# Stick-breaking weights times values: values stationary on two 64-column strips, output transposed back

## The chip, the cores and the metric

The kernel runs on one core of a Trainium2 chip. The metric is the device time of one execution in microseconds (us); times of engines below are from one profiled execution. Engines are called PE (TensorE; PEld is its weight load), DVE (VectorE), ACT (ScalarE), POOL (GpSimd) and SP (SyncE, which here only issues DMAs).

## What is computed

One step of a two-layer encoder. Each layer projects 1024 prompt rows and 8 x 16 sample rows, runs two attention branches, merges them and adds the result to x. The branch that the change touches is stick-breaking attention, for 8 heads of 64 dimensions:

```python
def sb_attn_block(q, k, v, q_pos, k_pos):
    z = jnp.einsum('bqhd,bkhd->bhqk', q, k).astype(jnp.float32) * (HEAD_DIM ** -0.5)
    mask = k_pos[None, :] < q_pos[:, None]
    log_fail = jnp.where(mask, jax.nn.log_sigmoid(-z), 0.0)
    after = lax.cumsum(log_fail, axis=3, reverse=True) - log_fail
    a = jnp.where(mask, jnp.exp(jax.nn.log_sigmoid(z) + after), 0.0)
    return jnp.einsum('bhqk,bkhd->bqhd', a.astype(v.dtype), v)
```

The last line is the product in question: weights `a` (queries x keys) times values `v` (keys x 64). The prompt is done in query blocks of 128 rows; block b needs keys 0 to 128(b+1).

## The kernel before

A layer has three phases: projection (`phase_project`), attention (`phase_attention`) and merge (`phase_merge`); a final norm closes. The change is in attention.

Attention runs a loop over h, four iterations a layer, eight in all. One iteration handles one differential-attention head (query blocks n = 0 to 7), two stick-breaking heads side by side (n = 8 to 15, query block n - 8) and, woven into these, four sample items i (two streams for each branch) with their cached keys and values. The order of all this is one list, `STEPS`, which `attention_steps` writes out ahead of time; every engine walks through the same list and does its share of each step, so the list sets the order on PE, DVE, ACT and SP alike. Function `merged` spreads several lists over each other evenly.

For a stick-breaking block n the steps are these. `scores` (PE) and `functions` (ACT) make sigmoids; `weights` (DVE) runs a scan and a multiplication for each of the two heads. `prob_t` transposes the weights on PE, four 128 x 128 blocks at a time, into PSUM tile `tr`, and they are copied to `wt`. `values` (PE, L795) multiplies: for each head u and key block j the transposed weights (128 x 128) are the stationary operand and 64 columns of values move; the sums land in `ov`, queries on partitions, one head in columns 0 to 63 and the other in 64 to 127. `out` (DVE, L1004) copies `ov` to the staging tile `o_st`, and SP stores it. All of this is fp32, and an fp32 product is run by PE as two matmul instructions.

Transposes of every kind (keys of the sample caches, `key_t`; weights, `prob_t`; sample weights, `c_prob_t`) go through one numbered series of rounds. Round r uses bank r % 2 of `tr` and is copied out by ACT if r is even, by DVE if r is odd (`COPIER`). PE may write a bank again when its last round is copied (`bank_free`). L718 are the transposes on PE, L880 the copies by ACT, L948 the copies by DVE.

The sample items share the engines: `c_scores` (L759, PE, four strips of 32 columns), `c_chunk` (L1018 to L1024, DVE: a small copy, a scan over 512 and a multiplication), `c_max` and `c_exp` (L922, ACT), `c_values` (L821, PE, four strips of 32 columns), `c_out` (DVE L1039 or L1041, then PE L832, then DVE L1045). The two lines of the list that the change adds to are in the loop over n: `probs` is the list of the block's transposes of weights, and it is merged with the sample's transposes or values in some blocks. In block n the product of block n - 1 has been put (`values`, `out`) ahead of `probs`.

Of the kernel before, what the change touches and what calls it, by code (L numbers as in the profile page):

```python
# [15 lines left out]
P = 128  # L16
# [7 lines left out]
NP_T = SEQ // P  # L24
# [373 lines left out]
ITEMS = 2 * NP_T  # L398
# [6 lines left out]
def attention_steps():  # L405

    steps, r = [], 0  # L410

    def add(*step):
        steps.append(step)

    def rounds(kind, *what):
        nonlocal r
        add(kind, *what, r)
        r += 1

# [12 lines left out]
    def sample_probs(i):  # L432
        return [(rounds, "c_prob_t", i, j) for j in range(KT // 4, -1, -1)]

    def sample_values(i):
        return [(add, "c_values", i, s) for s in range(NPIECE)]

    def scores(n, m):
        add("scores", n, m)
        if n < NP_T:  # L440
            add("max", n, m)

    def values(n):
# [12 lines left out]
    for n in range(ITEMS):  # L456
        i, q = n // 4, n % 4
        s = NPIECE - 1 - q
        keys = [(rounds, "key_t", i, s, c) for c in range(NC)]
        if q == 0:  # L460

            keys.insert(1, (rounds, "new_key_t", i))
        if n == NP_T - 1:
            merged(slice_in(1))
        work = [(add, "weights", n)]
        if n + 1 < ITEMS:
            work += [(scores, n + 1, 0), (add, "functions", n + 1, 0), (scores, n + 1, 1), (add, "functions", n + 1, 1)]
        work += [(add,) + step for step in scan_next]
        if q == 1 and 1 <= i <= 2:
            work.append((add, "c_max", i - 1))  # L470
        if n:
            work.append((values, n - 1))
        merged(keys, work)
        if q == 0:
            add("c_queries", i)
            chunk(i, NEW)
        if q == 1 and 1 <= i <= 2:
            add("c_exp", i - 1)
        probs = [(rounds, "prob_t", n, u, j) for u in range(1 if n < NP_T else 2) for j in range((n % NP_T + 4) // 4)]
        if i and q == 2:  # L480
            merged(sample_probs(i - 1), probs)
        elif i and q == 3:
            merged(sample_values(i - 1), probs)
            add("c_out", i - 1)
        else:
            merged(probs)
        scan_next = []
        if q == 0:
            scan_next.append(("c_chunk", i, NEW))
        chunk(i, s)  # L490
        scan_next.append(("c_chunk", i, s))
    for step in scan_next:
        add(*step)
    merged(sample_probs(CITEMS - 1), [(values, ITEMS - 1)])
    merged(sample_values(CITEMS - 1))
    add("c_out", CITEMS - 1)
    return steps, r


def phase_attention(nc, l, dram, const):  # L500
# [9 lines left out]
    with scope:  # L510
# [14 lines left out]
        wt = sbuf("B_wt", [P, 2, SEQ])  # L525
        stats = [sbuf(f"B_stats{p}", [P, 8]) for p in range(2)]
        o_st = sbuf("B_o_st", [P, 4, P])

        k_in = [sbuf(f"B_k{s}", [P, PIECE, BLK]) for s in range(4)]
        v_in = [sbuf(f"B_v{s}", [P, PIECE, BLK]) for s in range(4)]  # L530
# [28 lines left out]
        last_key = {s[1:3]: s[-1] for s in STEPS if s[0] == "key_t"}  # L559
        last_slice = {s[1]: s[-1] for s in STEPS if s[0] == "slice_t"}  # L560
        last_prob = {s[1]: s[-1] for s in STEPS if s[0] == "prob_t"}
        last_cprob = {s[1]: s[-1] for s in STEPS if s[0] == "c_prob_t"}
        SBC = 2 * CHUNKS
        NCH = CITEMS * CHUNKS
# [21 lines left out]
        def copied_one(eng, h, r):  # L586
            n = NTH[r] + 1 if r >= 0 else NTH[r] + 1 - COPIES[COPIER[r % ROUNDS]]
            eng.wait_ge(F[COPIER[r % ROUNDS]], h * COPIES[COPIER[r % ROUNDS]] + n)
# [10 lines left out]
        with nc.Block() as block:  # L599

            @block.sync
            def _(sp):
# [30 lines left out]
                def body(h, last):  # L633
                    for step in STEPS:
# [11 lines left out]
                        elif kind == "c_values":  # L646
                            i, s = step[1:]
                            if not (last and i == CITEMS - 1):
                                sp.wait_ge(S["c_v_used"], h * (CITEMS * NPIECE) + (i * NPIECE + s + 1))
                                load_value_piece(*of(h, i + 1), s)  # L650
                                if s == NPIECE - 1:
                                    sp.wait_ge(S["c_pv"], h * CITEMS + (i + 1))
                                    load_new(*of(h, i + 1), v_new, "v", S["vn_in"])
                        elif kind == "scores" and step[1:] == (0, 0):

                            turned(sp, h, last_slice[0])
                            load_queries_keys(h, 1)
                            sp.wait_ge(S["pv_done"], h * ITEMS)
                            load_slice(h, nat_v[1], dram["v_sb"][l], v_nat_sems[1])
                        elif kind == "scores" and step[1:] == (NP_T, 0) and not last:  # L660
                            turned(sp, h, last_slice[1])
                            load_queries_keys(h + 1, 0)
                        elif kind == "out":
                            n = step[1]
                            dst = dram["o_da" if n < NP_T else "o_sb"]
                            qb = n % NP_T
                            cols = bass.ds(h * P - P, P)
                            sp.wait_ge(S["o_ready"], h * ITEMS + (n + 1))
                            sp.dma_start(dst[qb * P:(qb + 1) * P, cols], o_st[:, n % 4, :]).then_inc(S[f"ost{n % 4}"], 16)
                            if n == NP_T - 1 and not last:  # L670

                                sp.wait_ge(S["pv_done"], h * ITEMS + NP_T)
                                load_slice(h + 1, nat_v[0], dram["v_da"][l], v_nat_sems[0])
                        elif kind == "c_out":
                            i = step[1]
                            row = bass.ds((h * 2 - 2 + i % 2) * DEC_SEQ + SEQ, DEC_SEQ)
                            sp.wait_ge(S["c_o_ready"], h * CITEMS + (i + 1))
                            for c in (1, 2, 3, 0):
                                sp.dma_start(dram["o_da" if i < 2 else "o_sb"][row, c * P:(c + 1) * P],
                                             co_st[c * DEC_SEQ:(c + 1) * DEC_SEQ, i % 2, :]).then_inc(S[f"cost{i % 2}"], 16)  # L680
# [19 lines left out]
            def _(pe):  # L700
# [8 lines left out]
                with pe.Fori(1, NC + 1) as h:  # L709
# [12 lines left out]
                    for step in STEPS:  # L722
# [61 lines left out]
                        elif kind == "values":  # L784
# [4 lines left out]
                            pe.wait_ge(S["o_ready"], h * ITEMS + n)  # L789
                            if qb == 0:  # L790
                                pe.wait_ge(v_nat_sems[a], h * 16 + 16)
                            for u in range(a + 1):
                                cols = slice(0, P) if a == 0 else slice(u * HD, (u + 1) * HD)
                                for j in range(qb + 1):
                                    last = nc.tensor.matmul(ov[:, cols], wt[:, u, j * P:(j + 1) * P], nat_v[a][:, j, cols],  # L795
                                                            start=(j == 0), stop=(j == qb))
                            last.then_inc(S["pv_done"], 1)
                        elif kind == "c_prob_t":
                            _, i, j, r = step
                            if j == KT // 4:  # L800
# [34 lines left out]
            def copy_round(eng, copy, h, step):  # L835
# [23 lines left out]
                elif kind == "prob_t":  # L859
# [2 lines left out]
                    turned(eng, h, r)  # L862
                    w = (min(4 * j + 4, n % NP_T + 1) - 4 * j) * P
                    copy(wt[:, u, 4 * j * P:4 * j * P + w], tr[:, r % 2, 0:w])
                elif kind == "c_prob_t":
                    _, i, j, r = step
                    eng.wait_ge(S["c_pv"], h * CITEMS + i)
# [58 lines left out]
            def _(dve):  # L926
# [16 lines left out]
                with dve.Fori(1, NC + 1) as h:  # L943
# [8 lines left out]
                    for step in STEPS:  # L952
# [43 lines left out]
                        elif kind == "out":  # L996
                            n = step[1]
                            dve.wait_ge(S["pv_done"], h * ITEMS + (n + 1))

                            dve.wait_ge(S[f"ost{n % 4}"], h * (4 * ITEMS) + 16 * (n // 4))  # L1000
                            if n < NP_T:
                                ins = nc.vector.tensor_scalar(o_st[:, n % 4, :], ov[:, 0:P], stats[n % 2][:, 4:5], None, ALU.mult)
                            else:
                                ins = nc.vector.tensor_copy(o_st[:, n % 4, :], ov[:, 0:P])  # L1004
                            ins.then_inc(S["o_ready"], 1)
                        elif kind == "c_chunk" and step[1] >= 2:
                            _, i, ch = step
# [484 lines left out]
```

## Time and profile before

| | |
|---|---|
| time, median of 3 runs (range) | 3617.23 us (3616.64 to 3622.75) |
| span of the profiled execution | 3607.5 us |
| PE busy | 3153.7 us, 87% |
| DVE busy | 1565.5 us, 43% |
| ACT busy | 1003.8 us, 28% |
| granted TensorE clock, mean | 0.923 of 2.4 GHz |
| the product in question, 64 columns moving (L795) | 1152 instructions, PE busy 155.8 us |

The span runs from the first to the last instruction of the profiled execution; the time includes what lies around it. A timeline row gives the start, the time until the last of its instructions has ended, the engine, line, operation and operands, the count and, in brackets, the idle time of the engine ahead of it and what ended it. Matmul instructions are pipelined, so one instruction lasts longer than the distance to the next. The granted clock has two levels here, 1.2 and 2.4 GHz, shown as 0.5 and 1.0; means lie between.

### The profile page before, as it was taken

How to read it: one execution, taken by the hardware profiler on the slowest of the kernel's cores; microseconds unless marked ns; L12 is line 12 of the kernel's file. 1: busy time of each engine (PE TensorE's matmuls, PEld its weight loads, DVE VectorE, ACT ScalarE, POOL GpSimd, SP SyncE). 2: the span in 40 equal slices, each digit the busy share in tenths (PEclk: the TensorE clock that was granted, in tenths of full speed). 3: DMA queues.
4: the chain of work that ended last, by engine and by line, in shares of the span. 5: the costliest groups of instructions: out<-in, count | busy, mean ns of one | idle time of the engine just before them, and what ended most of it. 6: DMA issues, size and time to landing. Idle time of an engine off the chain costs nothing. (4 is left out here: it accounts for less than half of the span.)

```text
span 3607.5 us, 52841 instructions
## 1 busy us (share of the span) xinstructions
PE 3153.7 (87%) x19664; PEld 2367.0 (66%) x19664; DVE 1565.5 (43%) x2399; ACT 1003.8 (28%) x1751; POOL 0.2 (0%) x4
## 2 busy tenths in 40 slices
PE   6999999788888888869889999988888888886896
PEld 4888888455565555658678888875555555555685
DVE  4522200454564555655263121005645547355643
ACT  3001111343433434321030011114424344342211
POOL 0000000000000000000000000000000000000000
PEclk9999999888988889979989999999889899898898
DMA  4322221655554554354242222117455544552534
GB/s 170 137 96 93 81 87 47 219 197 175 166 170 147 195 181 145 122 194 140 94 147 100 94 93 96 73 69 242 166 176 179 198 162 150 177 180 92 191 129 162
DMA packets 288645, 516.62 MB, mean 143 GB/s; under 512 B 19040, under 2 KB 89824, under 8 KB 282208
## 3 DMA queue, kind: packets, MB, share of 16 engines
q1 hardware_dynamic: 288432, 513.72, 41.2%
q8 instruction: 140, 2.29, 0.3%
q14 instruction: 73, 0.60, 0.1%
HBM read 433.43 MB, written 84.93 MB: 144 GB/s over the span
## 5 line engine op out<-in xcount | busy, mean ns | idle before, releaser
L185 PE MATMUL A_acc<-A_w_hi,A_ht_hi 128*128 128x512 f32 x1728 | 676.2, 391 | 5.9 <-DVE A_w_lo L326 5.9
L185 PE MATMUL A_acc<-A_w_hi,A_ht_lo 128*128 128x512 f32 x1728 | 674.5, 390 | 0.0
L185 PE MATMUL A_acc<-A_w_lo,A_ht_hi 128*128 128x512 f32 x1728 | 674.3, 390 | 0.0
L185 PEld LDWEIGHTS A_acc<-A_w_hi,A_ht_hi 128*128 128x128 f32 x1728 | 325.7, 189 | 73.9 <-issue 6.6
L718 PE MATMUL B_tr<-ident,B_k 128*128 128x128 f32 x2048 | 335.8, 301 | 43.4 <-DVE B_ckt L948 27.3
L185 PEld LDWEIGHTS A_acc<-A_w_hi,A_ht_lo 128*128 128x128 f32 x1728 | 325.6, 188 | 68.2
L185 PEld LDWEIGHTS A_acc<-A_w_lo,A_ht_hi 128*128 128x128 f32 x1728 | 325.9, 189 | 67.3
L774 PE MATMUL B_sc<-B_kt,B_qt 64*128 64x512 f32 (+3 forms) x768 | 343.2, 556 | 7.7 <-DVE B_kt L948 7.7
L718 PEld LDWEIGHTS B_tr<-ident,B_k 128*128 128x128 f32 x2048 | 240.7, 152 | 162.4 <-issue 59.5
L948 DVE COPY B_ckt<-B_tr 128x512 f32<-128x512 f32 x272 | 186.8, 687 | 138.7 <-PE B_tr L718 138.1
L795 PE MATMUL B_ov<-B_nat_v,B_wt 128*128 128x64 f32 (+1 forms) x1728 | 231.1, 290 | 0.0
L718 PE MATMUL B_tr<-ident,B_ew 128*128 128x128 f32 x864 | 152.6, 297 | 83.6 <-DVE B_ckt L948 60.7
L795 PEld LDWEIGHTS B_ov<-B_nat_v,B_wt 128*128 128x128 f32 x1728 | 224.6, 209 | 0.0
L231 ACT ACTIVATE A_w_hi<-A_w_raw 128x2048 fp32r<-128x2048 f32 x48 | 89.4, 1908 | 467.4 <-PE A_acc L185 462.6
L774 PEld LDWEIGHTS B_sc<-B_kt,B_qt 64*128 64x128 f32 x768 | 133.0, 201 | 125.4 <-issue 123.6
L326 DVE TENSOR_TENSOR A_w_lo<-A_w_raw,A_w_hi 128x2048 fp32r<-128x2048 f32 x48 | 107.9, 2288 | 195.0 <-ACT A_w_hi L231 194.9
L373 DVE COPY A_stage<-A_acc 128x512 f32<-128x512 f32 x72 | 49.7, 691 | 295.6 <-PE A_acc L185 265.9
L759 PE MATMUL B_csc<-B_ckt,B_qzc 128*32 128x512 f32 x1024 | 157.8, 691 | 20.6 <-DVE B_co_st L1045 12.7
L718 PEld LDWEIGHTS B_tr<-ident,B_ew 128*128 128x128 f32 x864 | 98.6, 148 | 116.3 <-issue 59.3
L993 DVE TENSOR_TENSOR_SCAN B_surv<-B_fun 128x255 f32<-128x255 f32 (+7 forms) x128 | 172.3, 1346 | 0.0
L967 DVE TENSOR_REDUCE B_stats<-B_sc 128x1 f32<-128x256 f32 (+7 forms) x128 | 97.0, 758 | 159.4 <-PE B_sc L776 159.4
L880 ACT ACTIVATE B_ckt<-B_tr 128x512 f32<-128x512 f32 x240 | 143.6, 598 | 71.4 <-PE B_tr L718 70.8
(140 smaller groups left out, 3611.5 us busy)
## 6 DMA issues: line engine op xcount, KB each, us to landing
B_k<-in_cache_da_k SPq DMA_DIRECT2D x64, 1024.0 KB, 5.3
B_v<-in_cache_da_v SPq DMA_DIRECT2D x64, 1024.0 KB, 9.6
B_k<-in_cache_sb_k SPq DMA_DIRECT2D x64, 1024.0 KB, 5.3
B_v<-in_cache_sb_v SPq DMA_DIRECT2D x64, 1024.0 KB, 9.6
A_w_raw<-in_w_in SPq DMA_DIRECT2D x48, 1024.0 KB, 5.5
tmp_gates<-A_stage SPq DMA_DIRECT2D x72, 256.0 KB, 2.0
D_gate<-tmp_gates SPq DMA_DIRECT2D x72, 256.0 KB, 3.8
D_w_raw<-in_w_merge SPq DMA_DIRECT2D x32, 512.0 KB, 6.0
```

The costliest lines, as they stand in the source:

```text
L185: last = nc.tensor.matmul(acc[:, i % RING, :], h[:, k, t * P:(t + 1) * P], w[:, b, k, :], start=(n == 0), stop=(n == 3 * KC - 1))
L231: nc.scalar.activation(w_hi[:, blk_buf(blk), half * HALF:(half + 1) * HALF, :], w_raw[:, half, :].rearrange("p (k c) -> p k c", k=HALF), A ...
L326: nc.vector.tensor_tensor(w_lo[:, b, half * HALF:(half + 1) * HALF, :], w_raw[:, half, :].rearrange("p (k c) -> p k c", k=HALF), w_hi[:, b ...
L373: nc.vector.tensor_copy(stage[:, i % RING, :], acc[:, i % RING, :]).then_inc(S["psum_free"], 1)
L718: last = nc.tensor.transpose(tr[:, r % 2, j * P:(j + 1) * P], block_, ident[:, :])
L759: last = nc.tensor.matmul(csc[32 * c:32 * c + 32, 0:w], qzc[:, c, :], keys[:, c, :], start=True, stop=not masked)
L774: nc.tensor.matmul(sc[:, m, c:e], qkt[0][m * HD:(m + 1) * HD, qb * P:(qb + 1) * P], qkt[1][m * HD:(m + 1) * HD, c:e], start=True, stop=(e ...
L795: last = nc.tensor.matmul(ov[:, cols], wt[:, u, j * P:(j + 1) * P], nat_v[a][:, j, cols], start=(j == 0), stop=(j == qb))
L880: nc.scalar.activation(dst, src, ACT.Copy, scale=1.0 if scale is None else scale).then_inc(S["f_a"], 1)
L948: nc.vector.tensor_copy(dst, src).then_inc(S["f_v"], 1)
L967: nc.vector.tensor_reduce(out=stats[n % 2][:, m:m + 1], in_=sc[:, m, 0:(n + 1) * P], axis=AX.X, op=ALU.min)\
L993: step_(nc.vector.tensor_tensor_scan(out_, in_, in_, 1.0, ALU.mult, ALU.bypass))
```

## The change

For the stick-breaking blocks the operands of the product are swapped: 64 columns of values (one head) are the stationary operand, and the 128 transposed weight columns (queries) move. The output then has dimensions on partitions: one head in partitions 0 to 63 of `ov`, the other in 64 to 127, each on its own 64 columns of the array. The two heads now alternate inside the loop over key blocks. Since the output is transposed, DVE copies it to a new tile `o_t` (two buffers), a new round `out_t` transposes it on PE, the round's copier writes `o_st`, and SP stores it from there. In the list, `out_t` of block n - 1 stands behind the first `prob_t` of block n; that of block 15 stands ahead of the last `c_out`. This makes 140 rounds of 132. The differential blocks are as before.

```diff
         probs = [(rounds, "prob_t", n, u, j) for u in range(1 if n < NP_T else 2) for j in range((n % NP_T + 4) // 4)]
+        if n > NP_T:
+            probs.insert(1, (rounds, "out_t", n - 1))
...
     merged(sample_values(CITEMS - 1))
+    rounds("out_t", ITEMS - 1)
     add("c_out", CITEMS - 1)
...
+        o_t = sbuf("B_o_t", [P, 2, P])
...
-                            for u in range(a + 1):
-                                cols = slice(0, P) if a == 0 else slice(u * HD, (u + 1) * HD)
-                                for j in range(qb + 1):
-                                    last = nc.tensor.matmul(ov[:, cols], wt[:, u, j * P:(j + 1) * P], nat_v[a][:, j, cols],
-                                                            start=(j == 0), stop=(j == qb))
+                            for j in range(qb + 1):
+                                first, end = j == 0, j == qb
+                                if a == 0:
+                                    last = nc.tensor.matmul(ov[:, 0:P], wt[:, 0, j * P:(j + 1) * P], nat_v[0][:, j, :], start=first, stop=end)
+                                else:
+                                    for u in range(2):
+                                        rows = slice(u * HD, (u + 1) * HD)
+                                        last = nc.tensor.matmul(ov[rows, 0:P], nat_v[1][:, j, rows], wt[:, u, j * P:(j + 1) * P],
+                                                                start=first, stop=end)
                             last.then_inc(S["pv_done"], 1)
+                        elif kind == "out_t":
+                            _, n, r = step
+                            bank_free(r)
+                            pe.wait_ge(S["o_ready"], h * ITEMS + (n + 1))
+                            transpose_round(r, [o_t[:, n % 2, :]])
...
+                elif kind == "out_t":
+                    _, n, r = step
+                    eng.wait_ge(S[f"ost{n % 4}"], h * (4 * ITEMS) + 16 * (n // 4))
+                    turned(eng, h, r)
+                    copy(o_st[:, n % 4, :], tr[:, r % 2, 0:P])
...
                             else:
-                                ins = nc.vector.tensor_copy(o_st[:, n % 4, :], ov[:, 0:P])
+
+                                turned(dve, h, out_round[n - 2] if n >= NP_T + 2 else out_round[n - 2 + NP_T] - ROUNDS)
+                                ins = nc.vector.tensor_copy(o_t[:, n % 2, :], ov[:, 0:P])
```

SP waits for the copy of the round instead of `out` before it stores.

Where instructions stand, at three places of an iteration. (`B_ew` are weights, `B_probs` sample weights, `B_o_t` the new tile; a row is a group of equal instructions that follow each other, and an fp32 product counts once here.) First PE in block 9, from the product of block 8 to the sample scores, before:

```order
L795 MATMUL B_ov<-B_nat_v1,B_wt 128x64 x2
L588 REGISTER_ALU
L718 MATMUL B_tr<-ident,B_ew1 128x128 x4
L753 REGISTER_ALU
L759 MATMUL B_csc<-B_ckt1,B_qzc 32x512 x4
```

and after:

```order
L807 MATMUL B_ov<-B_wt,B_nat_v1 64x128 x2
L593 REGISTER_ALU
L726 MATMUL B_tr<-ident,B_ew1 128x128 x2
L813 REGISTER_ALU
L726 MATMUL B_tr<-ident,B_o_t 128x128
L593 REGISTER_ALU
L726 MATMUL B_tr<-ident,B_ew1 128x128 x2
L761 REGISTER_ALU
L767 MATMUL B_csc<-B_ckt1,B_qzc 32x512 x4
```

The four transposes of weights were two rounds, the first in ACT's bank, the second in DVE's; the new one stands between them in DVE's bank, and the second round of weights takes the bank of the first. Next PE in block 15, from the product of block 14, before:

```order
L795 MATMUL B_ov<-B_nat_v1,B_wt 128x64 x14
L816 REGISTER_ALU
L821 MATMUL B_csc<-B_v0,B_pt 32x128 x16
L781 REGISTER_ALU
L718 MATMUL B_tr<-ident,B_ew1 128x128 x4
L821 MATMUL B_csc<-B_v1,B_pt 32x128 x16
```

and after:

```order
L807 MATMUL B_ov<-B_wt,B_nat_v1 64x128 x14
L789 REGISTER_ALU
L726 MATMUL B_tr<-ident,B_ew1 128x128 x4
L833 REGISTER_ALU
L838 MATMUL B_csc<-B_v0,B_pt 32x128 x16
L593 REGISTER_ALU
L813 REGISTER_ALU
L726 MATMUL B_tr<-ident,B_o_t 128x128
L838 MATMUL B_csc<-B_v1,B_pt 32x128 x16
```

The first burst of sample values stood ahead of the block's first transposes and now stands behind them, and the new transpose is between two bursts. Last DVE in block 11, from the copy of block 10's product to the sample output, before:

```order
L1004 COPY B_o_st<-B_ov 128x128
L584 REGISTER_ALU
L948 COPY B_wt<-B_tr 128x512
L1034 REGISTER_ALU
L1035 RECIPROCAL B_cstats1<-B_cstats1 128x1
L76 REGISTER_ALU
L1036 TENSOR_TENSOR B_cstats1<-B_cstats1,lam_row 128x1
L76 REGISTER_ALU
L1037 REGISTER_ALU
L1039 TENSOR_SCALAR B_osc<-B_csc,B_cstats1 128x128
```

and after:

```order
L1028 COPY B_o_t<-B_ov 128x128
L589 REGISTER_ALU
L970 COPY B_wt<-B_tr 128x512
L589 REGISTER_ALU
L970 COPY B_wt<-B_tr 128x512
L1058 REGISTER_ALU
L1059 RECIPROCAL B_cstats1<-B_cstats1 128x1
L76 REGISTER_ALU
L1060 TENSOR_TENSOR B_cstats1<-B_cstats1,lam_row 128x1
L76 REGISTER_ALU
L1061 REGISTER_ALU
L1063 TENSOR_SCALAR B_osc<-B_csc,B_cstats1 128x128
```

DVE has a second copy of weights ahead of the sample output; before, ACT had it.

## Rows read from the trace of the kernel before

**Rows 1.** The page, first line: span and number of instructions.

```profile
span 3607.5 us, 52841 instructions
```

**Rows 2.** PE's waits, 755 to 872 us: for whom, us, times, longest.

```profile
PE B_tr L718 <- DVE B_ckt L948: 8.4, 6, 4.6
```

**Rows 3.** Timeline of PE: bursts of values (L795) and of sample values (L821).

```profile
785.32 1.95 PE L821 MATMUL B_csc<-B_v,B_pt 128*32 128x128 f32 x64
...
824.26 2.79 PE L795 MATMUL B_ov<-B_nat_v,B_wt 128*128 128x64 f32 x24
826.89 0.27 PE L809 MATMUL B_tr<-ident,B_probs 128*16 128x128 f32 x1
...
835.54 3.24 PE L795 MATMUL B_ov<-B_nat_v,B_wt 128*128 128x64 f32 x28
...
838.71 1.08 PE L821 MATMUL B_csc<-B_v,B_pt 128*32 128x128 f32 x32
```

**Rows 4.** Timeline around block 9: exponential, PE's wait, ACT's copy.

```profile
760.30 2.02 ACT L922 ACTIVATE B_probs<-B_probs,B_cstats 128x2064 f32<-128x2064 f32 x1 [3.52 <-DVE B_cstats L1029]
...
761.01 0.66 PE L718 MATMUL B_tr<-ident,B_ew 128*128 128x128 f32 x2 [4.56 <-DVE B_ckt L948]
761.61 1.94 PE L759 MATMUL B_csc<-B_ckt,B_qzc 128*32 128x512 f32 x8
...
762.32 0.36 ACT L880 ACTIVATE B_wt<-B_tr 128x256 f32<-128x256 f32 x1
```

**Rows 5.** Timeline around block 10: DVE's sample chunk, ACT's key copy, next sample scores.

```profile
768.51 0.14 DVE L1018 COPY B_csurv<-B_csurv 128x1 f32<-128x1 f32 x1
...
770.10 0.69 DVE L1024 TENSOR_TENSOR B_probs<-B_csurv,B_csig 128x512 f32<-128x512 f32 x1
...
771.28 0.60 ACT L880 ACTIVATE B_ckt<-B_tr 128x512 f32<-128x512 f32 x1
...
778.03 1.06 PE L759 MATMUL B_csc<-B_ckt,B_qzc 128*32 128x512 f32 x8
```

**Rows 6.** Timeline at the end of block 11: DVE's copy, last prob round, sample output.

```profile
787.90 0.69 DVE L948 COPY B_wt<-B_tr 128x512 f32<-128x512 f32 x1 [1.11 <-PE B_tr L718]
...
790.03 0.66 PE L718 MATMUL B_tr<-ident,B_ew 128*128 128x128 f32 x4
790.16 0.35 DVE L1039 TENSOR_SCALAR B_osc<-B_csc,B_cstats 128x128 f32<-128x128 f32 x1 [1.31 <-PE B_csc L826]
790.61 0.43 PE L832 MATMUL B_csc<-B_osc,pair_sum 128*64 128x128 f32 x2
```

**Rows 7.** Timeline in blocks 12 and 13: a wait of PE, a wait of DVE.

```profile
801.55 0.26 PE L759 MATMUL B_csc<-B_ckn,B_qzc 128*32 128x16 f32 x8 [0.92 <-DVE B_qzc L962]
...
814.65 0.29 DVE L1004 COPY B_o_st<-B_ov 128x128 f32<-128x128 f32 x1 [0.33 <-PE B_ov L795]
```

**Rows 8.** Timeline in blocks 14 and 15: copies by DVE and what PE starts.

```profile
823.03 0.69 DVE L948 COPY B_ckt<-B_tr 128x512 f32<-128x512 f32 x1
...
823.77 0.66 PE L718 MATMUL B_tr<-ident,B_k 128*128 128x128 f32 x4 [0.39 <-DVE B_ckt L948]
...
827.00 0.60 PE L718 MATMUL B_tr<-ident,B_probs 128*128 128x128 f32 x4
...
842.22 0.63 PE L718 MATMUL B_tr<-ident,B_ew 128*128 128x128 f32 x4 [2.43 <-DVE B_ckt L948]
...
844.19 0.28 DVE L1004 COPY B_o_st<-B_ov 128x128 f32<-128x128 f32 x1
...
847.34 0.66 PE L718 MATMUL B_tr<-ident,B_ew 128*128 128x128 f32 x4
...
847.92 0.43 PE L832 MATMUL B_csc<-B_osc,pair_sum 128*64 128x128 f32 x2
```

**Rows 9.** Windows, block 8's to block 10's values: stretch, length, busy times, PEclk, DMA.

```profile
755.67:783.94 28.27, 23.61 (x105) 14.13 (x104) 18.61 (x27) 14.54 (x24) 0.00 (x0) 0.70 0.24 80
...
2762.78:2787.09 24.31, 18.76 (x105) 10.97 (x104) 18.42 (x27) 14.43 (x24) 0.00 (x0) 0.86 0.29 93
```

More of the change, by code:

```diff
@@ L561, in phase_attention @@
         last_prob = {s[1]: s[-1] for s in STEPS if s[0] == "prob_t"}
+        out_round = {s[1]: s[-1] for s in STEPS if s[0] == "out_t"}
         last_cprob = {s[1]: s[-1] for s in STEPS if s[0] == "c_prob_t"}
@@ L662, in body @@
                             load_queries_keys(h + 1, 0)
-                        elif kind == "out":
+                        elif (kind == "out" and step[1] < NP_T) or kind == "out_t":
                             n = step[1]
@@ L667, in body @@
                             cols = bass.ds(h * P - P, P)
-                            sp.wait_ge(S["o_ready"], h * ITEMS + (n + 1))
+                            if n < NP_T:
+                                sp.wait_ge(S["o_ready"], h * ITEMS + (n + 1))
+                            else:
+                                copied_one(sp, h, out_round[n])
                             sp.dma_start(dst[qb * P:(qb + 1) * P, cols], o_st[:, n % 4, :]).then_inc(S[f"ost{n % 4}"], 16)
@@ L791, in _ @@
                                 pe.wait_ge(v_nat_sems[a], h * 16 + 16)
-                            for u in range(a + 1):
-                                cols = slice(0, P) if a == 0 else slice(u * HD, (u + 1) * HD)
-                                for j in range(qb + 1):
-                                    last = nc.tensor.matmul(ov[:, cols], wt[:, u, j * P:(j + 1) * P], nat_v[a][:, j, cols],
-                                                            start=(j == 0), stop=(j == qb))
-                            last.then_inc(S["pv_done"], 1)
+                            for j in range(qb + 1):
+                                first, end = j == 0, j == qb
+                                if a == 0:
+                                    last = nc.tensor.matmul(ov[:, 0:P], wt[:, 0, j * P:(j + 1) * P], nat_v[0][:, j, :], start=first, stop=end)
+                                else:
+                                    for u in range(2):
+                                        rows = slice(u * HD, (u + 1) * HD)
+                                        last = nc.tensor.matmul(ov[rows, 0:P], nat_v[1][:, j, rows], wt[:, u, j * P:(j + 1) * P],
+                                                                start=first, stop=end)
+                            last.then_inc(S["pv_done"], 1)
+                        elif kind == "out_t":
[3 more added lines that the diff above has]
+                            transpose_round(r, [o_t[:, n % 2, :]])
                         elif kind == "c_prob_t":
@@ L998, in _ @@
                             dve.wait_ge(S["pv_done"], h * ITEMS + (n + 1))
-                            dve.wait_ge(S[f"ost{n % 4}"], h * (4 * ITEMS) + 16 * (n // 4))
                             if n < NP_T:
+                                dve.wait_ge(S[f"ost{n % 4}"], h * (4 * ITEMS) + 16 * (n // 4))
                                 ins = nc.vector.tensor_scalar(o_st[:, n % 4, :], ov[:, 0:P], stats[n % 2][:, 4:5], None, ALU.mult)
                             else:
-                                ins = nc.vector.tensor_copy(o_st[:, n % 4, :], ov[:, 0:P])
+                                turned(dve, h, out_round[n - 2] if n >= NP_T + 2 else out_round[n - 2 + NP_T] - ROUNDS)
+                                ins = nc.vector.tensor_copy(o_t[:, n % 2, :], ov[:, 0:P])
                             ins.then_inc(S["o_ready"], 1)
```

## The prediction

> **What bounds the kernel now.** The first view is the page: the span is 3607.5 us [rows 1], and the three runs have a median of 3617.2 us, so 9.7 us lie around the span. The change touches one phase, attention, whose loop body runs 8 times (4 iterations in each of 2 layers, some 220 us each), and of a body the second half, query blocks 8 to 15. I read the iteration from 651.5 to 872.0 us; the others have the same order. The second view is PE's waits in that half: 8.4 us, in six waits, for copies by DVE out of the two transpose banks [rows 2]. So the half has two limits that take turns: PE's own work, and the loop "PE transposes into a bank, DVE or ACT empties it, PE may write it again", with DVE also carrying the scans. PE time saved in front of such a wait is worth nothing. The third view is the timeline around each block, which says which of the two it is, block by block.
>
> **What the swap saves.** Before, a key block of a query block costs 4 matmul instructions (two heads, two fp32 passes each). 24 of them take 2.79 us and 28 take 3.24 [rows 3]: 0.45 us for four. After, it is again 4 instructions, on two 64-column strips, 128 columns moving. That form is not in the trace; the nearest is the sample values, four 32-column strips with 128 columns moving: 64 instructions take 1.95 us, 32 take 1.08 [rows 3], so 32 cost 0.87 and four strips finish one pass each in 0.109. Two strips for two passes would be 0.22 us. Gain 0.23 us a key block if the strips run side by side; 0.01 if they take turns (4 x 0.109 = 0.44). I take the first, the row with strips. An iteration has 36 key blocks, all have 288: at most 66 us.
>
> **What it adds on PE.** Eight single transposes an iteration, 0.11 us each. And changes between whole array and strips: from 824.26 to the next burst at 826.89 the array stays whole (2.63 us for 24), from 835.54 to 838.71 it goes to strips (3.17 for 28); of the 0.54 between them 0.45 are the four instructions, so a change costs about 0.1 us [rows 3]. I count 16 more of them an iteration. The Trainium skill ("TensorEngine Tiling (Array Packing)", Key Properties) says that a change of tiling mode drains TensorE; the 0.1 us is what this trace shows of it, and the sum would be the same by either.
>
> **What it moves.** Each new transpose takes a round, so a bank and a copier (even rounds ACT, odd rounds DVE). It stands after the first prob round of the next query block. Two things follow. PE, at the new transpose, waits until DVE has copied out that block's product, and all prob rounds, sample transposes and strips behind it on PE wait too. And every later round changes its bank and copier, until the next insertion turns it back. Below, D is how much later than before PE runs after each block; all starts are those of before plus the D so far.
>
> Block 9: before, PE waits 4.56 us (until 761.01), transposes, and starts the sample scores at 761.61. Now the new transpose has that bank, and the second prob round needs the other one, which ACT empties only after its 2.02 us exponential: copy from 762.32 for 0.36 [rows 4], so 762.73, plus the same 0.60 gives 763.3. **D = 1.7.** The saving in block 8 ends in that wait.
>
> Block 10: DVE now copies the third key round, which ACT took at 771.28, and its sample chunk (768.51 to 770.79, 2.28 us) stands behind that: 773.0 + 0.69 + 2.28 = 776.0, output copy and a 16-row copy (now on DVE) to 776.6. Before that PE may not write the bank of the first prob round. 19 transposes are left, 2.1 us, with one turn of a DVE bank in them (0.7 to the copy, 0.69 in it, part of it covered) 3.5 in all: 780.1 against 778.03 [rows 5]. **D = 2.0.** The saving of block 9 lies ahead of this wait.
>
> Block 11: three key blocks give 0.7 back, the change into strips takes 0.1, the new transpose between two strip bursts costs 0.11 and two changes: D = 1.7. Then the last prob round belongs to DVE instead of ACT. It starts at 790.03 + 1.7, DVE's copy 0.7 later takes 0.69, and only then comes the sample output (read at 790.16, PE's use of it at 790.61, so 0.45): 793.6 against 790.61 [rows 6]. **D = 3.0.**
>
> Block 12: PE waits 0.92 us for DVE there [rows 7], so the saving of block 11 is lost; DVE has one 512-wide copy less ahead of it, the new transpose costs 0.1. **D = 2.5.**
>
> Block 13: the saving is 5 x 0.23 less two changes, 0.95. DVE waited only 0.33 us for that product (814.65) [rows 7], so its copy can come 0.33 earlier, and the new transpose and the prob rounds behind it wait for it. I take no change. **D = 2.5.**
>
> Block 14: the first key round's copy falls to DVE, which is in its scans until 823.03. The third key round then starts at 823.77, where before the fourth did. DVE copies that third round (824.5 to 825.2), then the 2.28 us chunk, output copy and 16-row copy: 828.1. Before that the second sample transpose may not start; it started at 827.00 [rows 8]. **D = 3.6**, and the saving of block 13 is gone.
>
> Block 15: prob round 0 waits for a DVE copy until 842.22 in either version, which swallows the saving of block 14. One strip burst ran ahead of this wait and now stands behind it: 0.87 + 0.1. Then the new transpose waits for DVE's output copy, 844.19 + 0.28 = 844.47, against PE's arrival at 843.75: 0.77, its own 0.11, a change 0.1. Then as in block 11 the last prob round is DVE's: 847.34 + 0.7 + 0.69 + 0.03 + 0.45 = 849.2 against 847.92 [rows 8]. **D = 6.85.** The last values, 8 key blocks, give 1.84 back less one change, and their own transpose costs 0.2: **5.3 us an iteration, 42 us for eight.**
>
> The Trainium skill ("TensorEngine Tiling (Array Packing)", Performance Considerations) warns that tiling speeds up TensorE but not the emptying of PSUM, and that this may become the limit. By that the 66 us stay on paper, which is what the blocks above say of this trace.
>
> **The clock.** In the stretch from block 8's values to block 10's the granted clock is 0.70 in this iteration and 0.86 in that at 2762.78, and the stretch takes 28.27 against 24.31 us [rows 9], with the same instructions (six of the eight are like the first, two like the second): 3.96 us for the time at the lower level (1.2 GHz). It follows the 4.56 us wait of block 9. The wait in block 15 grows from 2.43 us [rows 8] by the strips that no longer run ahead of it (1.0) and the saving of block 14 (1.4) to about 5. If it is followed by the same fall in six of eight iterations, as that of block 9 is, that is 24 us. Bounds: 0, and 10 us an iteration (both waits longer), 80 us. I take 24.
>
> Forecast: 42 + 24 = 66 us more; span 3607.5 + 66 = 3673, time 3617 + 66 = **3683 us**.
>
> **Rivals.** (a) Faster: the rounds are not late for PE. If DVE's output copies and the bank copies are done when PE comes, all of 66 us is gained less 64 transposes (7 us) and 128 changes (13): 46 us, 3571. It decides at the new transposes: PE must find the product copied. For it speaks that the copy is 0.28 us and issued early; against it that DVE stands in chunk and scans at five of the eight places. 10%. (b) The change doesn't do what it says, strips take turns: then the counted gains of block 11 (0.7) and the last values (1.8) go too, 2.5 us an iteration: 3703. The four strips of the sample values speak against it. 12%. (c) The clock does not react: 42 us, 3659; 20%. (d) The clock falls for longer at both waits: 3617 + 42 + 80 = 3739; 13%. (e) The delays are half of mine and the clock stays, so that the time ends within 0.2% or just above: 10%, half of it each.
>
> **How the numbers follow.** A measurement of this kernel can tell about 0.2% (7 us) from no change. The forecast itself has 35%. Slower: 35 + 12 + 20 + 13 + 5 = 85%; same 5%; faster 10%. The range leaves out (a) and most of (e) below and part of (d) above: 3630 to 3745.
>
> **What would show it.** In the profile after: values bursts of 0.22 us a key block (right) or 0.44; transposes of the new output tile that wait for DVE's copy, most in blocks 9, 13 and 15; PE's waits for DVE and ACT copies in that half well over 8.4 us; the sample output of blocks 11 and 15 later by more than 1 us; iterations longer by 5 us at equal clock. It is wrong if the iterations get shorter in spite of these waits, or if the copies' turns are hidden because PE is late for other reasons.

## The result and the profile after

| | before | after |
|---|---|---|
| time, median (range) | 3616.93 us (3588.51 to 3622.75) | 3675.95 us (3664.79 to 3688.6) |
| span of the profiled execution | 3607.5 us | 3674.0 us |
| granted TensorE clock, mean | 0.923 | 0.912 |

The change makes the kernel slower: ratio 1.0173 [1.0128, 1.0217], 59 us. The page of after and its groups by line (busy us, mean ns of one, idle us of the engine ahead of it):

```profile
span 3674.0 us, 53225 instructions
...
L807 PE MATMUL B_ov<-B_wt,B_nat_v 128*64 128x128 f32 x1152 | 90.4, 310 | 0.0
...
L726 PE MATMUL B_tr<-ident,B_o_t 128*128 128x128 f32 x64 | 22.8, 357 | 38.6 <-DVE B_o_t L1028 38.0
...
L849 PE MATMUL B_csc<-B_osc,pair_sum 128*64 128x128 f32 x64 | 13.9, 298 | 24.7 <-DVE B_osc L1065 12.5 <-DVE B_osc L1063 12.2
```

The product itself is quicker: PE is busy with it for 90.4 us where it was 155.8. Its bursts in the timeline of after, the counterpart of [rows 3]:

```profile
804.12 1.09 PE L807 MATMUL B_ov<-B_wt,B_nat_v 128*64 128x128 f32 x16
...
817.79 1.31 PE L807 MATMUL B_ov<-B_wt,B_nat_v 128*64 128x128 f32 x20
...
830.47 2.68 PE L807 MATMUL B_ov<-B_wt,B_nat_v 128*64 128x128 f32 x24
...
842.52 1.75 PE L807 MATMUL B_ov<-B_wt,B_nat_v 128*64 128x128 f32 x28
```

Four instructions more (one key block) take 0.22 us more: 16, 20 and 28 in 1.09, 1.31 and 1.75 us. The two strips run side by side. The burst of 24 ran at the lower clock and took 2.68 us. So the time is lost elsewhere. Block 9, the counterpart of [rows 4]:

```profile
761.26 0.28 DVE L1028 COPY B_o_t<-B_ov 128x128 f32<-128x128 f32 x1
...
761.59 0.47 PE L726 MATMUL B_tr<-ident,B_o_t 128*128 128x128 f32 x1 [4.55 <-DVE B_o_t L1028]
763.21 0.69 PE L726 MATMUL B_tr<-ident,B_ew 128*128 128x128 f32 x2 [1.14 <-ACT B_wt L902]
763.83 1.94 PE L767 MATMUL B_csc<-B_ckt,B_qzc 128*32 128x512 f32 x8
```

The old wait (4.56, now 4.55 us) is there under another name, and behind it a new one of 1.14 us, for ACT's copy of the first round of weights. Blocks 10 to 13 ([rows 5 to 7]):

```profile
776.83 0.52 PE L726 MATMUL B_tr<-ident,B_ew 128*128 128x128 f32 x3 [1.05 <-DVE B_pt L970]
...
794.44 0.43 PE L849 MATMUL B_csc<-B_osc,pair_sum 128*64 128x128 f32 x2 [1.52 <-DVE B_osc L1063]
...
806.78 0.26 PE L767 MATMUL B_csc<-B_ckn,B_qzc 128*32 128x16 f32 x8 [1.57 <-DVE B_qzc L984]
...
819.76 0.33 PE L726 MATMUL B_tr<-ident,B_o_t 128*128 128x128 f32 x1
820.61 1.35 PE L726 MATMUL B_tr<-ident,B_ew 128*128 128x128 f32 x8 [0.52 <-ACT B_wt L902]
```

Blocks 14 and 15 ([rows 8]):

```profile
828.99 1.56 PE L726 MATMUL B_tr<-ident,B_k 128*128 128x128 f32 x8 [0.65 <-DVE B_ckt L970]
...
849.10 1.08 PE L726 MATMUL B_tr<-ident,B_ew 128*128 128x128 f32 x4 [4.84 <-DVE B_ckt L970]
...
851.99 0.48 PE L726 MATMUL B_tr<-ident,B_o_t 128*128 128x128 f32 x1
...
859.03 0.43 PE L849 MATMUL B_csc<-B_osc,pair_sum 128*64 128x128 f32 x2 [0.98 <-DVE B_osc L1065]
```

In this iteration the new transpose waits for DVE's copy of the product in block 9 only; in 10 to 15 no idle time stands at it. Over the eight iterations it waits in all eight in block 9 (4.55 us each) and in four in block 13 (0.17 to 1.07 us). The sample outputs of blocks 11 and 15 wait 1.52 and 0.98 us behind DVE's copy of weights. PE's waits over the four iterations of the first layer (for whom; us, times, longest), before:

```profile
PE B_tr L718 <- DVE B_ckt L948: 44.0, 40, 4.6
...
PE B_tr L718 <- DVE B_pt L948: 5.5, 17, 0.4
...
PE B_csc L832 <- DVE B_osc L1041: 1.7, 4, 0.4
```

and after:

```profile
PE B_tr L726 <- DVE B_ckt L970: 35.1, 32, 4.8
...
PE B_tr L726 <- DVE B_o_t L1028: 18.4, 5, 4.5
...
PE B_tr L726 <- DVE B_pt L970: 13.2, 25, 1.6
...
PE B_csc L849 <- DVE B_osc L1065: 6.2, 8, 1.0
PE B_csc L849 <- DVE B_osc L1063: 6.1, 4, 1.5
```

The waits put down to DVE's copies of cached keys (`B_ckt`) have 9 us less and those for the product's copy 18 us more. The 18 are the exchange in block 9 (four times 4.5); of what left `B_ckt` there, 9.6 us come back in block 15, whose wait is 4.84 us for 2.43. New are the waits for copies of sample weights (+7.7) and for sample outputs (+10.6).

The last view is windows, from one start of sample scores on PE to the next: length, busy times of PE, PEld, DVE, ACT and POOL, granted clock (the first number behind POOL's). Before, blocks 9 to 10, 13 to 14, 14 to 15, and from block 15's sample output to the next:

```profile
761.61:778.03 16.42, 16.32 (x62) 9.77 (x62) 8.73 (x14) 8.05 (x15) 0.00 (x0) 0.57 0.22 72
...
816.46:832.17 15.71, 14.35 (x90) 9.36 (x89) 12.29 (x15) 8.38 (x13) 0.00 (x0) 1.00 0.27 87
832.17:848.91 16.74, 13.41 (x208) 10.35 (x207) 12.78 (x16) 3.86 (x7) 0.00 (x0) 1.00 0.36 117
...
847.92:865.16 17.24, 12.95 (x197) 10.70 (x196) 4.56 (x9) 2.88 (x5) 0.00 (x0) 0.90 0.72 257
```

and after:

```profile
763.83:780.35 16.52, 14.68 (x64) 7.91 (x63) 6.72 (x13) 7.48 (x13) 0.00 (x0) 0.67 0.21 68
...
821.89:839.06 17.17, 15.23 (x91) 9.62 (x91) 12.47 (x16) 8.40 (x13) 0.00 (x0) 0.90 0.24 86
839.06:860.02 20.96, 14.24 (x209) 10.11 (x209) 13.37 (x17) 3.54 (x7) 0.00 (x0) 0.84 0.47 151
...
859.03:876.54 17.51, 12.99 (x197) 9.65 (x197) 4.48 (x9) 2.55 (x5) 0.00 (x0) 0.71 0.54 188
```

The clock falls in more places than before: in blocks 14 and 15, and, in this iteration, further in the last values (the tail), whose product is cheaper now and which still take as long.

### The profile page after: what moved, and what is told of

It reads as the page before. It is cut to its first block and busy times, and to the rows that moved or that the text cites. A ratio compares the mean times of both kernels' runs of the same rounds, so it can differ in the third digit from the quotient of the medians.

```text
span 3674.0 us, 53225 instructions
## 1 busy us (share of the span) xinstructions
PE 3147.6 (86%) x19728; PEld 2311.5 (63%) x19728; DVE 1575.5 (43%) x2431; ACT 1011.2 (28%) x1783; POOL 0.2 (0%) x4
## 5 line engine op out<-in xcount | busy, mean ns | idle before, releaser
L726 PE MATMUL B_tr<-ident,B_k 128*128 128x128 f32 x2048 | 347.2, 310 | 44.6 <-DVE B_ckt L970 27.0
L726 PEld LDWEIGHTS B_tr<-ident,B_k 128*128 128x128 f32 x2048 | 250.9, 157 | 167.2 <-issue 77.3
L970 DVE COPY B_ckt<-B_tr 128x512 f32<-128x512 f32 x256 | 176.0, 688 | 191.5 <-PE B_tr L726 191.0
L767 PE MATMUL B_csc<-B_ckt,B_qzc 128*32 128x512 f32 x1024 | 167.7, 731 | 21.3 <-DVE B_co_st L1069 12.6
L902 ACT ACTIVATE B_ckt<-B_tr 128x512 f32<-128x512 f32 x256 | 153.1, 598 | 82.4 <-PE B_tr L726 82.3
L970 DVE COPY B_wt<-B_tr 128x512 f32<-128x512 f32 (+3 forms) x136 | 73.7, 542 | 154.3 <-PE B_tr L726 154.3
L838 PE MATMUL B_csc<-B_v,B_pt 128*32 128x128 f32 x4096 | 139.5, 289 | 0.0
```

The costliest lines, as they stand in the source:

```text
L726: last = nc.tensor.transpose(tr[:, r % 2, j * P:(j + 1) * P], block_, ident[:, :])
L767: last = nc.tensor.matmul(csc[32 * c:32 * c + 32, 0:w], qzc[:, c, :], keys[:, c, :], start=True, stop=not masked)
L838: last = nc.tensor.matmul(csc[32 * c:32 * c + 32, 0:P], pt[:, j, 32 * c:32 * c + 32], v_in[s][:, j % PIECE, c * P:(c + 1) * P], start=(j = ...
L902: nc.scalar.activation(dst, src, ACT.Copy, scale=1.0 if scale is None else scale).then_inc(S["f_a"], 1)
L970: nc.vector.tensor_copy(dst, src).then_inc(S["f_v"], 1)
```

## The experiments

All were timed beside the kernel before (medians 3608 to 3609 us). The change itself was timed beside 3617, so a difference between a run and the change can be off by some 8 us. The edits are shown abridged; what only follows from them (semaphores, stores) is left out. First the two halves of the change.

**e1_swap_only**: before, with the swapped product, but no transpose back (the output stays transposed, so that part of the computation is left out).

```diff
-   last = matmul(ov[:, cols], wt[:, u, keys_j], nat_v[a][:, j, cols])
+   last = matmul(ov[rows, 0:P], nat_v[1][:, j, rows], wt[:, u, keys_j])
```

> The swap alone: the product on two 64-column strips as in the change, but no new round; DVE copies ov straight to o_st, so the heads' outputs of the stick-breaking branch are stored untransposed (that part of the computation is left out). Theory (the rounds cost, the swap pays, most of its 66 us of PE time ends in waits): faster than before, by the 2.5 us an iteration that blocks 11 and 15 keep and a little in other blocks, 20 to 30 us, so 3587 to 3597 us. Rival 1 (the saving is all on the path and the rounds cost over 100): 3560 or less. Rival 2 (the strips themselves cost, by changes of mode or by a lower clock): 3617 or more.

Measured 3573.74 us, 0.9906 [0.9879, 0.9932]: 35 us gained of the 66 that PE saves, more than the 20 to 30 expected. The stretch up to block 9's sample scores is not shortened at all (35.85 us in both): the saving ends in a wait there, as expected.

**e2_rounds_only**: after, with the product of before; the rounds and the transposes back are as in after, so the output comes out transposed.

```diff
-   last = matmul(ov[rows, 0:P], nat_v[1][:, j, rows], wt[:, u, keys_j])
+   last = matmul(ov[:, cols], wt[:, u, keys_j], nat_v[a][:, j, cols])
```

> The rounds alone: product as before (weights stationary), but its copy goes to o_t, is transposed in the new rounds and stored from there (so these outputs come out transposed, wrongly placed). Theory: the cost of the rounds without the swap's gain, the change plus 20 to 30 us: 3695 to 3710. Rival 1 (saving all on the path): the change plus 50 or more, 3726 and up. Rival 2 (the strips cost): 3640 or less.

Measured 3733.36 us, 1.0336 [1.0306, 1.0365]. The rounds alone cost 124 us, and the swap takes 57 of it back. That is the range of the first rival (3726 and up), not of the theory: beside the rounds the swap is worth more than alone (35 in e1). In the profiled executions 30 us each of it lie in block 12 and in the last values; in e2 seven of eight stretches up to block 12's sample scores run at a clock of 0.52 to 0.63.

**e3_late**: after, with the new transpose behind the block's last round of weights.

```diff
-            probs.insert(1, (rounds, "out_t", n - 1))
+            probs.append((rounds, "out_t", n - 1))
```

> The change with the new round behind the last round of weights of a block instead of behind the first. Theory: PE then no longer waits for DVE's output copy and block 15's strip burst stands where it stood, but the copiers of the later rounds are still shifted: some 15 us less than the change, 3655 to 3665. If the wait at the new transpose were the whole cost: about 3590 to 3600. If the place does not matter: 3676.

Measured 3683.94 us, 1.0207 [1.0182, 1.0232]. A miss: later is not cheaper. But the loss is in one place: the stretch up to block 13's sample scores takes 18.1 to 18.7 us in every iteration, at a clock of 0.57 to 0.59, and is 47 us longer in all than in after; the other stretches of the second half are 29 us shorter together. What brings the clock down there was not tried.

**e4_own_bank**: after, with the new transpose outside the rounds. It goes to free columns of `ov`, ACT copies it, and every round keeps the bank and copier of before.

```diff
-            probs.insert(1, (rounds, "out_t", n - 1))
+            probs.insert(1, (add, "out_turn", n - 1))
-                            transpose_round(r, [o_t[:, n % 2, :]])
+                            transpose(ov[:, P:2 * P], o_t[:, n % 2, :], ident).then_inc(S["o_turned"], 1)
```

> The change with the new transpose at the same place, but outside of the rounds: it writes a free part of ov's bank and ACT copies it from there, so no other round changes its bank or copier. What is left of the cost is PE's wait for DVE's output copy and the moved strip burst of block 15. Theory: most of the cost is in the shifted rounds, so 3605 to 3635. If the cost is the wait for the output copy: close to the change, 3660 to 3676.

Measured 3559.88 us, 0.9868 [0.9837, 0.9899]: 116 us below the change and 49 below before, beyond what was expected. Its block 9:

```profile
976.17 0.48 PE L813 MATMUL B_ov<-ident,B_o_t 128*128 128x128 f32 x1 [4.54 <-DVE B_o_t L1027]
976.44 0.63 PE L725 MATMUL B_tr<-ident,B_ew 128*128 128x128 f32 x2
977.01 1.94 PE L766 MATMUL B_csc<-B_ckt,B_qzc 128*32 128x512 f32 x8
```

The wait for the product's copy is the same 4.54 us; the 1.14 behind it is gone. So what costs is the sharing of rounds. (One thing more differs: all 64 copies to `o_st` are ACT's here; in after ACT has 40 and DVE 24.) The sharing has two sides, which the next two part: the shift of the other rounds' copiers, and the extra turn of a bank.

**e5_shift_only**: e4, but each new transpose flips bank and copier of all later rounds.

```diff
+        banks.append((r + flips) % 2)      # flips: new transposes so far
```

> The new transposes lie outside the two shared banks, as in e4_own_bank, but each one flips the bank and the copier of every later round, as in the change; the two rounds on either side of a flip then share a bank. If the change's cost lies in the shifted copiers (DVE copies behind its scans and its sample chunk, ACT behind its exponentials): 3630 to 3660 us. If it lies in the bank turn that the new transpose itself takes: 3560 to 3590.

**e6_turn_only**: after, but old rounds keep their bank and copier; the new transpose takes the bank opposite to the round ahead of it.

```diff
+        banks.append(1 - banks[-1] if kind == "out_t" else (r - flips) % 2)
```

> The change's rounds, but every round that was there before the change keeps its bank and copier; the new transpose takes the bank opposite to that of the round ahead of it, so it shares its bank with the round behind it. If the shifted copiers are what costs: 3570 to 3610 us. If the extra bank turn is: 3650 to 3676.

Measured: e5 3664.21 us, 1.0166 [1.014, 1.0193]; e6 3584.8 us, 0.9942 [0.9926, 0.9958]; e5 lies just above the range given for shifted copiers, e6 in it. The shift alone costs 104 us over e4, the extra turn 25; together 129, where after is 116 over e4, so the two overlap. The shift includes that two rounds in a row use one bank at each new transpose, which is the 1.14 us wait of block 9; this and the change of copier were not parted. In e6 the waits that were new in after are back near those of before:

```profile
PE B_tr L728 <- DVE B_o_st L972: 7.7, 20, 0.4
PE B_tr L728 <- DVE B_pt L972: 7.4, 20, 0.5
...
PE B_csc L851 <- DVE B_osc L1067: 0.6, 4, 0.2
```

and the extra turn is seen in the first line: rounds that wait for the copy of the output, 7.7 us a layer.

Two runs look for a still better form of e4.

**e7_own_late**: the new transpose behind the last round of weights.

```diff
-            probs.insert(1, (add, "out_turn", n - 1))
+            probs.append((add, "out_turn", n - 1))
```

> e4_own_bank with the new transpose behind the last prob round of the next block instead of behind the first. If the wait for the output copy costs something at its place: 5 to 15 us less than e4_own_bank, 3545 to 3555. If it is hidden or only moves another wait: about 3560.

**e8_act_copy**: ACT copies the product to `o_t` instead of DVE.

```diff
-   dve: tensor_copy(o_t[:, n % 2, :], ov[:, 0:P])
+   act: activation(o_t[:, n % 2, :], ov[:, 0:P], Copy)
```

> e4_own_bank with ACT instead of DVE copying each product out before its new transpose, which takes 0.28 us eight times an iteration from DVE. If DVE's queue is what PE waits for in the second half: 3545 to 3555 us. If ACT's exponentials then hold the product back: 3565 to 3580.

Measured: e7 3590.48 us, 0.9957 [0.9943, 0.997], e8 3573.96 us, 0.9912 [0.9895, 0.993]; neither is better than e4. e7 is worse; e8 lies in the range given for ACT's exponentials, but its interval touches that of e4 and the second halves of its iterations are as long as e4's in the profiled executions (1092.9 and 1093.4 us in all), so that cause is not shown. For e7 neither expectation held. Together with e3 it shows that a later place gains nothing; why e7 is worse stays open (its mean clock is 0.924, e4's 0.934).

Where the shift costs, in two runs on e6. **e9_shift_last** and **e10_shift_others**:

```diff
-   (r - flips) % 2
+   r % 2 if flips in (7,) else (r - flips) % 2          # e9: behind block 15's transpose
+   r % 2 if flips in (1, 3, 5) else (r - flips) % 2     # e10: behind those of 9, 11, 13
```

> e6_turn_only, but the rounds between the new transpose in block 15 and the last one have the shifted bank and copier of the change again; all others keep theirs. By the prediction's step for block 15 (last prob round becomes DVE's, 1.3 us an iteration, 10 us in all, and the clock term of 24 us): 3615 to 3620 us. If only the copiers and not the clock matter there: 3595.

> The other way round: the rounds behind the new transposes of blocks 9, 11 and 13 have the shifted bank and copier, those behind that of block 15 the old ones. By the prediction's D for these blocks (2.0 in 9 and 10, 1.0 in 11, 1.1 in 14: 4.1 us an iteration, 33 in all): 3615 to 3625 us. If the larger part of the change's 91 us over e6_turn_only comes from these three stretches: 3640 to 3660.

Measured: e9 3620.94 us, 1.0034 [1.0019, 1.005], e10 3650.86 us, 1.0094 [1.006, 1.0127]; 36 and 66 us over e6, in all 102 where the whole shift makes 91 (after against e6). The rest is twice what the prediction had (33). Block 15's third has the expected size (34), but not by the expected sum: its clock term of 24 goes with the long wait of block 15, and that is 4.74 us in e6 as in e9. In the profiled executions block 15's stretch is 7.5 us longer and the last values 11.2, which is what the copiers do there, clock included; the remainder lies in stretches that this edit leaves alone (16 us in six first halves of iterations, 9 up to block 10's sample scores), whose clock fell for longer.

The clock, in two runs. **e11_after_busy** and **e12_own_busy** are after and e4 with transposes of `ident` that nothing reads, put into two long waits of PE.

```diff
+   if step[:2] == ("out_t", NP_T):                 # block 9; "out_turn" in e12
+       for _ in range(36): transpose(sc[:, 0, BLK:BLK + P], ident, ident)
+   if step[:4] == ("prob_t", ITEMS - 1, 0, 0):     # block 15
+       for _ in range(40): transpose(sc[:, 0, 0:P], ident, ident)
```

> The changed kernel, with PE kept at work through two of its long waits: 36 transposes that nothing reads ahead of the new transpose in block 9, 40 ahead of the first prob round of block 15 (4.0 and 4.4 us at the full clock, in waits of 4.5 and 4.8). If the granted clock falls because of these waits, as the prediction's clock term has it: 24 us less for block 15 and as much again for block 9, 3625 to 3655. If the fall comes from something else: 3670 to 3690.

> The same two sets of transposes in e4_own_bank, the fastest form so far. If the clock falls because of the two waits: 3530 to 3550 us. If not: 3555 to 3575.

Measured: e11 3647.74 us, 1.0106 [1.0073, 1.0138], 28 us below after; e12 3546.55 us, 0.9827 [0.9805, 0.9849], 13 below e4, and the fastest of all (its interval touches e4's, its slowest run is not slower than e4's fastest). The window from block 9's sample scores to block 10's, in e4:

```profile
977.01:989.55 12.54, 11.34 (x63) 6.21 (x63) 8.40 (x14) 7.83 (x17) 0.00 (x0) 0.85 0.26 90
```

and in e12:

```profile
973.45:984.40 10.95, 9.67 (x64) 5.67 (x63) 8.40 (x14) 8.08 (x17) 0.00 (x0) 1.00 0.32 104
```

The same work takes 1.59 us less at the full clock; in before the stretch took 16.42 at 0.57. All eight iterations of e12 take 10.9 to 11.0 us here, those of e4 12.5 (six) and 15.6 (two). That the fall behind block 9 comes from PE's idle time ahead of it is shown by this, for e4. In e11 it goes in only four of the eight iterations (12.2 us, where after has 16.5 in most). The other four still fall behind block 9, and again, longer than after, between block 11's sample output and the sample scores of block 12:

```profile
995.44:1011.15 15.71, 14.27 (x63) 8.12 (x63) 6.83 (x13) 7.48 (x13) 0.00 (x0) 0.67 0.23 72
...
1026.14:1044.56 18.42, 17.06 (x75) 10.62 (x75) 8.65 (x13) 6.22 (x13) 0.00 (x0) 0.52 0.63 226
```

In e11 PE still waits 0.61 us for the product's copy and 1.28 for ACT's behind the added transposes; whether these waits bring the falls about was not tried. The Trainium skill ("TensorE: Matmul & The Clock Gate", What's actually happening) has the clock set by how busy PE has been; e12 agrees, with work that computes nothing.

## Why the prediction was right, and where it was not

Forecast 3683 us, measured 3675.95; the span was to grow by 66 us and grew by 66.5. The sum is nearer than its terms, and that is luck, as the table shows. For each stretch of the second half of an iteration, from starts on PE in the timelines, summed over the eight iterations; the column "predicted" is eight times the step in D:

| stretch, up to | predicted | after less before | e4 less before | shift (e5 less e4) | extra turn (e6 less e4) |
|---|---|---|---|---|---|
| sample scores of block 9 | +13.6 | +14.0 | +2.7 | +11.2 | +5.2 |
| of block 10 | +2.4 | +7.1 | -16.2 | +15.7 | +3.8 |
| of block 11 | +8.0 | +12.1 | -0.7 | +12.7 | 0.0 |
| of block 12 | -4.0 | +9.2 | -0.5 | +10.0 | -1.5 |
| of block 13 | 0.0 | +5.5 | -2.7 | +12.2 | +4.0 |
| of block 14 | +8.8 | +9.6 | -2.5 | +7.6 | +7.3 |
| sample output of block 15 | +26.0 | +31.4 | +20.9 | +12.7 | -0.6 |
| its last sample output | -12.4 | -18.9 | -36.7 | +14.4 | +1.7 |

The columns of measured times hold the clock too; the predicted one does not, its 24 us for the clock come on top, at block 15. The stretches up to block 14 were forecast at +28.8 and measured +57.5. Block 15 and the last values were forecast at +37.6 with the clock and measured +12.5. The two errors, 29 and 25 us, cancel; -3.5 us lie outside these stretches.

- **The swap.** 0.22 us a key block, as forecast; rival (b) falls.
- **Block 9.** D = 1.7, and its stretch is 1.75 us longer in each iteration (37.60 against 35.85), by the mechanism named: the second round of weights behind ACT.
- **Blocks 10 and 11.** Mechanisms right (waits of 1.05 for `B_pt` and 1.52 for the sample output). Block 11's step was 1.0 a time and is 1.51 in seven iterations and 1.56 in one (14.99 against 13.48 us, both at clock 1.00): the term was too small.
- **Block 12.** The failed step: "DVE has one 512-wide copy less ahead of it" was to give 0.5 back. At equal clock the stretch is 0.11 us longer instead (13.07 against 12.96; below, first the line of before, then that of after). The sample scores behind PE's wait start 9.88 us into the stretch for 10.04 before, so 0.16 came back; behind them the new transpose and a wait of 0.68 us for DVE's copy of weights (0.58 for ACT's before) take more than that. That PE's own wait grew from 0.92 to 1.57 us is the saving of block 11 being lost in it, as forecast: e4 has 1.63 there and no longer stretch. The rest of the +9.2 is a fall of the clock in six of the eight iterations, as in the third line, of after too.

```profile
791.51:804.47 12.96, 11.11 (x73) 7.44 (x74) 8.85 (x13) 5.70 (x12) 0.00 (x0) 0.95 1.00 356
...
3077.35:3090.42 13.07, 10.57 (x75) 6.63 (x75) 8.48 (x13) 6.22 (x13) 0.00 (x0) 0.95 0.84 303
...
795.34:809.66 14.32, 11.82 (x75) 6.83 (x75) 8.57 (x13) 6.24 (x13) 0.00 (x0) 0.86 0.78 278
```

- **Blocks 13 and 14.** No gain in 13 and a wait for DVE's first key copy in 14, as forecast. In 13 one iteration at a clock of 0.59 (17.52 against 11.33 us) makes more than the whole +5.5. Block 14's step was 1.1 and is 0.64 to 0.89 in the three iterations at the full clock (16.35 and 16.60 against 15.71); the rest is the clock, for which no term stood in either.
- **Block 15.** The wait of 2.43 us was to grow to about 5, and is 4.84; the strips run behind it and the last round of weights is DVE's, as forecast. The 0.77 us for DVE's output copy did not come: at 851.99 PE doesn't wait, since the burst that moved behind the wait covers the copy. Of the +31.4, 20.9 stand in e4 too, where no round is shared (its wait is 4.83), and 11.1 already in e1, where no burst has moved.
- **Last values.** Forecast 1.55 us less, without a clock. In after every tail takes 17.5 us, at a clock of 0.71 in the one shown; of before four take 17.2 to 17.8 at 0.81 to 0.90 and four 22 to 23 at 0.63 to 0.69. The step missed that the tail of before is already at the lower level for much of its time in half of its iterations.
- **The clock.** By the mean clocks, PE spends 2 x (1 - 0.912) x 3674 = 647 us at the lower level, which counts as 0.5, and 2 x (1 - 0.923) x 3607.5 = 556 before. The 91 us more, at the prediction's own rate ([rows 9]: 3.96 us for 10.2 us more at that level), are 35 us, an estimate; where PE waits at the lower level nothing is lost, so it may be less. The term of 24 is of that order, but it stood at the wrong place. At block 15 the longer wait costs less: in e1, where it grows from 2.43 to 3.82 us and the clock of the stretch falls from 1.00 to 0.90, that stretch is 11.1 us longer over the eight iterations; with the wait filled, e12 has 6.5 us less there than e4 and e11 8.5 less than after. The other falls are spread over blocks 10 to 14. Rival (c), no reaction, falls by e11 and e12; (d), 3739, would need falls longer than these.
- **What moved the time.** Of the prediction's two causes, the shift of banks and copiers is the one: e5 has 104 us by it alone. The wait for the product's copy at the new transpose costs nothing to speak of, as e4 has the same wait and is 49 us faster than before. Rival (a), 46 us gained if the rounds are not late for PE, had the condition wrong: it takes not an earlier copy of the product, but rounds that keep their copiers. That its price is near the 49 of e4 is chance: it adds up PE time, and e4 gains 16.2 us in block 10's stretch, where six iterations run at 0.85 and before has 0.57 in the one shown, and 36.7 in the last values, where all run at 0.89 and half of before's at 0.63 to 0.69; it loses 20.9 in block 15. e1, with no transposes back, gains 35.

The rule in the prediction from the Trainium skill ("TensorEngine Tiling (Array Packing)", PSUM Bottleneck in Performance Considerations) bears up in part. In block 9 the emptying of the banks does swallow the gain: in e1, with no emptying added, that stretch is not shortened. The 31 us that e1 doesn't keep of the 66 are not all of this kind; some 14 lie in six first halves of iterations (profiled executions), which the edit leaves alone and whose clock fell for longer. And the loss of the change is not more emptying (e6 adds the same copies and is faster than before); it is who does it, and when.

## What to carry to other kernels

Where rounds alternate between two copiers, one new round turns over every later assignment until the next one is inserted; a tuned list depends on which copier is free at each place, so give a new round its own buffer, or hold the old assignments fixed, and only then judge the change. Cost a faster product at the first wait behind it. Where PE must wait in any case, look at the granted clock of the stretch behind the wait: idle time can be paid a second time there. And check a forecast that comes out right stretch by stretch, as terms that miss can cancel.

## What was not expected

- 76 useless transposes in each of the eight iterations make the kernel faster: e12 against e4, 3546.55 against 3559.88 us.
- Shifted copiers cost four times the round itself (104 against 25 us), although DVE and ACT are busy for only 43 and 28% of the span.
- The change, with its new transpose out of the shared rounds, gains: e4 is 49 us faster than the kernel before it was timed against (3609.1), and e12 62 (3608.31 less 3546.55).
